# A gate chunk that needs no norm goes first: a convolution block on eight cores

## The chip, the cores and the metric

The kernel runs on the 8 cores of one Trainium2 chip, each with 256 of the 2048 tokens. The metric is the time on the device of the slowest core, in microseconds (us). The engines are named as in the profile: PE (TensorE, its weight loads apart as PEld), DVE (VectorE), ACT (ScalarE), POOL (GpSimd) and SP (SyncE), whose queue issues all DMAs.

## The reference

Of a longer program with one layer (DEPTH is 1), this is what is computed, in float32:

```python
def rmsnorm(x, g):
    y = x * lax.rsqrt(jnp.mean(x * x, axis=-1, keepdims=True) + EPS)
    return y * g

def conformer_conv_mixer(h, w_in, w_dw, b_dw, ln_g, ln_b, w_out):
    a, b, gate = jnp.split(h @ w_in, 3, axis=-1)      # w_in: 1024 x 6144
    v = a * jax.nn.sigmoid(b)
    v = causal_dwconv(v, w_dw) + b_dw                 # 31 taps, 2048 channels
    v = layernorm(v, ln_g, ln_b)
    return (jax.nn.silu(v) * jax.nn.silu(gate)) @ w_out

out = rmsnorm(x + conformer_conv_mixer(rmsnorm(x, norm_g), ...), final_g)
```

The norm of a token is one number, so x times norm_g, multiplied with the gate's columns of w_in, gives the gate but for that number.

## The kernel before

Channels lie on the 128 partitions, tokens run along the free dimension; each core also has 32 tokens ahead of its own, which the convolution needs (T is 288, TOK 256). The work goes by chunks. An input chunk is 128 columns of w_in, 8 blocks of 128 rows (KD is 8): of part A (a), part B (b, goes through a sigmoid) or part G (the gate). `chunk_order` writes their order out: for each of eight pairs of blocks the chunks B, A, B, A, then gates by GATES_AFTER_PAIR, and the remaining gates behind the last pair. Index 0 to 47 are input chunks, 48 to 63 chunks of w_out.

Each engine has an instruction queue of its own and runs it in order; semaphores tie them. SP loads each chunk's weight into one of six slots of w_raw, chunk i + 6 after chunk i's slot is free. A chunk is either full (FULL, plain float32 matmuls on w_raw and h, `L732`) or split: ScalarE copies its high part (`make_hi`, `L364`), VectorE subtracts it for the remainder (`make_lo`, `L493`; for the first seven output chunks GpSimd, `L691`), and TensorE makes three products of the high parts and remainders of weights and h (`L739`). A full chunk holds its slot until its matmuls are done, a split one until its remainder is made. ScalarE and VectorE are LOOK = 3 chunks ahead with this.

At the start TensorE sums the squares of x over the channels (`L710`), GpSimd takes the power -1/2, VectorE spreads it on diagonals, and TensorE's spread matmuls (`L716`) put 1/rms on all partitions in bc_ps. GpSimd has meanwhile multiplied x by norm_g into h (`L668`); VectorE multiplies four pieces of h by bc_ps in place (`L576`), ScalarE copies h_hi (`L424`), VectorE makes h_lo (`L580`).

Then the main loop has a step for each chunk. ScalarE drains the previous chunk's result from PSUM (the sigmoid at `L376`, a gate at `L380`; the first RAW_GATES gates are only copied, and one silu over them follows late, `L447`), splits a weight, and makes products of v with 14 of the 31 taps (`L405`, `L408`), which GpSimd adds (`L681`, `L686`). VectorE makes the other 17 taps (`L537` to `L543`) and merges both (`L514`). How many products and taps belong to each step is planned ahead by `paced`. ScalarE's squares (`L414`) and TensorE's sums of the convolution and its squares (`L757`, `L761`) are put into the loop at SQUARE_STEP and SUM_STEP, which follow from that plan. After the loop ScalarE drains the last gate, squares pair 6, makes the high parts of the output chunks 51 to 54, then the silu of the raw gates and the square of pair 7; the layer norm, the gating, the split of the result y and the output projection (`L790`) follow.

The place where ScalarE and VectorE prepare h:

```python
for i in range(LOOK - 1):
    make_hi(i)
for n in range(X_PIECES):
    act.wait_ge(h_set, n + 1)
    nc.scalar.activation(part(h_hi, n, KX * T), part(h, n, KX * T), ACT.Copy).then_inc(h_hi_set, 1)
make_hi(LOOK - 1)
```

Of the kernel before, what the change touches and what calls it, by code (L numbers as in the profile page):

```python
# [16 lines left out]
P = 128  # L17
# [6 lines left out]
BLOCKS = E // P  # L24
# [12 lines left out]

PART_A, PART_B, PART_G = 0, 1, 2
GATES_AFTER_PAIR = (0, 1, 1, 1, 1, 1, 1, 1)
FULL_CHUNKS = (0,)  # L40
FULL_GATES = tuple(range(6, 16))
ACT_TAPS = 14
DVE_TAPS = TAPS - ACT_TAPS
# [8 lines left out]
MERGE_AT = 8  # L52
Y_GROUPS = [(0, 1), (1, 2)] + [(c, c + 2) for c in range(2, BLOCKS, 2)]
LAST_K = 4


def chunk_order():

    order, gates = [], iter(range(BLOCKS))
    for p in range(PAIRS):  # L60
        for blk in (2 * p, 2 * p + 1):
            order += [(PART_B, blk), (PART_A, blk)]
        order += [(PART_G, next(gates)) for _ in range(GATES_AFTER_PAIR[p])]
    return order + [(PART_G, blk) for blk in gates]
# [6 lines left out]

FULL = [i < N_IN and (i in FULL_CHUNKS or ORDER[i][0] == PART_G and ORDER[i][1] in FULL_GATES) for i in range(N_ALL)]

RAW_GATES = sum(GATES_AFTER_PAIR[:PAIRS - 1])


def nth_split(i):
# [88 lines left out]
def conv_block_kernel(nc, xT, x_rows, ident_in, vec_in, w_dw, final_g, w_in, w_out, out):  # L166
# [4 lines left out]
    with ctx:  # L171
# [3 lines left out]
        def place(name, cols, dtype, at=None):  # L175

            if at is None:
                at = used[0]
                used[0] = at + 4 * cols
            return nc.alloc_sbuf_tensor_at(name, [P, cols], dtype, offset=at)  # L180

        act_at = used[0]
        x_sb = place("x_sb", KD * T, f32)
        h = place("h", KD * T, f32)
        h_hi = place("h_hi", KD * T, f32r)
        h_lo = place("h_lo", KD * T, f32r)
        w_raw = place("w_raw", RAW * D, f32)
# [19 lines left out]
        stat = place("stat", 64, f32)  # L207
        assert used[0] <= 229344, used[0]

        x_sq = place("x_sq", KD * T, f32, c_at)  # L210
        x_sum = place("x_sum", T, f32, prod_at)
        y_hi = place("y_hi", BLOCKS * TOK, f32r, act_at)
# [56 lines left out]
        x_gained, h_set, h_hi_set, h_lo_set = sem("x_gained"), sem("h_set"), sem("h_hi_set"), sem("h_lo_set")  # L269
        hi_set, lo_set, lo_set_pool, mm_done = sem("hi_set"), sem("lo_set"), sem("lo_set_pool"), sem("mm_done")  # L270
        sig_ready, v_ready, gate_ready, raw_silu = sem("sig_ready"), sem("v_ready"), sem("gate_ready"), sem("raw_silu")
        prod_ready, pool_added, tap_done = sem("prod_ready"), sem("pool_added"), sem("tap_done")
        conv_done, shift_bc, shift_set, centered = sem("conv_done"), sem("shift_bc"), sem("shift_set"), sem("centered")
        squared, square_used, mean_sq = sem("squared"), sem("square_used"), sem("mean_sq")
# [83 lines left out]
        def _(act):  # L358
# [58 lines left out]
            for n in range(X_PIECES):  # L417
                act.wait_ge(x_in[n], 16)
                nc.scalar.activation(part(x_sq, n, KX * T), part(x_sb, n, KX * T), ACT.Square).then_inc(x_squared, 1)
            for i in range(LOOK - 1):  # L420
                make_hi(i)
            for n in range(X_PIECES):
                act.wait_ge(h_set, n + 1)
                nc.scalar.activation(part(h_hi, n, KX * T), part(h, n, KX * T), ACT.Copy).then_inc(h_hi_set, 1)  # L424
            make_hi(LOOK - 1)
            act.wait_ge(wdw_in, 16)
            for i in range(N_IN):
                if i:
# [15 lines left out]
                make_hi(i)  # L444

            act.wait_ge(gate_ready, RAW_GATES)
            nc.scalar.activation(gate[:, 0:RAW_GATES * TOK], gate[:, 0:RAW_GATES * TOK], ACT.Silu).then_inc(raw_silu, 1)  # L447
            square(PAIRS - 1)
            act.wait_ge(square_used, PAIRS)
# [37 lines left out]
        def _(dve):  # L487
# [77 lines left out]
            for n in range(X_COLS):  # L565
                nc.vector.tensor_scalar(diag[0:XC, n * XC:(n + 1) * XC], ident[0:XC, 0:XC], x_r[:, n:n + 1], None,
                                        op0=ALU.mult).then_inc(x_diag, 1)
            make_lo(0)
            make_lo(1)

            dve.wait_ge(x_bc, 1)
            for n in range(X_PIECES + 1):
                if n < X_PIECES:
                    dve.wait_ge(x_gained, KX * (n + 1))
                    piece = part(h, n, KX * T).rearrange("p (k t) -> p k t", t=T)
                    nc.vector.tensor_tensor(piece, piece, bc_ps[:, 0:T].unsqueeze(1).broadcast_to([P, KX, T]), ALU.mult)\  # L576
                      .then_inc(h_set, 1)
                if n:
                    dve.wait_ge(h_hi_set, n)
                    nc.vector.tensor_tensor(part(h_lo, n - 1, KX * T), part(h, n - 1, KX * T),  # L580
                                            part(h_hi, n - 1, KX * T).bitcast(f32), ALU.subtract).then_inc(h_lo_set, 1)
            for i in range(2, LOOK):
                make_lo(i)
            dve.wait_ge(wdw_in, 16)
            for i in range(N_IN):
                if i:
                    glu(i - 1)
                make_lo(i + LOOK)
                conv_steps(DVE_UNTIL[i - 1] if i else 0, DVE_UNTIL[i])
            conv_steps(DVE_UNTIL[N_IN - 1], len(CONV))  # L590
# [71 lines left out]
        @block.gpsimd  # L662
        def _(pool):
            pool.wait_ge(vec_in_sem, 16)
            for k in range(KD):
                if k % KX == 0:
                    pool.wait_ge(x_in[k // KX], 16)
                nc.gpsimd.tensor_scalar(part(h, k, T), part(x_sb, k, T), nrm[:, k:k + 1], 1.0,  # L668
                                        op0=ALU.mult, op1=ALU.mult).then_inc(x_gained, 1)
            pool.wait_ge(const_set, 1)  # L670
            pool.wait_ge(x_eps_set, 1)
            nc.gpsimd.tensor_tensor(x_r, x_eps, half4[0:XC, 0:X_COLS], ALU.pow).then_inc(x_rstd, 1)
            for p in range(PAIRS):
                for j in range(1, ADDS):
                    for side in range(2):
                        total = part(pacc, (2 * p + side) % PACC, 2 * TOK)
                        pool.wait_ge(prod_ready, 2 * ACT_TAPS * p + 4 * j + 2 * side + 2)
                        if j > 1:
                            pool.wait_ge(pool_added, adds_through(p, j - 1, side))
                        fill = 2 * (ADDS - 1) * p + 2 * (j - 1) + side  # L680
                        nc.gpsimd.tensor_tensor(total, total, part(prod, fill % PROD, 2 * TOK), ALU.add)\  # L681
                          .then_inc(pool_added, 1)
                for side in range(2):
                    total = part(pacc, (2 * p + side) % PACC, 2 * TOK)
                    pool.wait_ge(pool_added, adds_through(p, ADDS - 1, side))
                    nc.gpsimd.tensor_tensor(total[:, 0:TOK], total[:, 0:TOK], total[:, TOK:2 * TOK], ALU.add)\  # L686
                      .then_inc(pool_added, 1)
            def make_lo(i):
                slot = nth_split(i) % SPLIT
                pool.wait_ge(hi_set, nth_split(i) + 1)  # L690
                nc.gpsimd.tensor_tensor(part(w_lo, slot, D), part(w_raw, i % RAW, D),  # L691
                                        part(w_hi, slot, D).bitcast(f32), ALU.subtract).then_inc(lo_set_pool, 1)

            for k in POOL_LO[:POOL_LO_FIRST]:
                make_lo(N_IN + k)
            pool.wait_ge(v_eps_set, 1)
            nc.gpsimd.tensor_tensor(v_r, v_eps, half4[:, 0:TILES], ALU.pow).then_inc(v_rstd, 1)
            for k in POOL_LO[POOL_LO_FIRST:]:
                make_lo(N_IN + k)
            for t in range(TILES):  # L700
                pool.wait_ge(row_eps_set, t + 1)
                nc.gpsimd.tensor_tensor(row_r[:, t:t + 1], row_eps[:, t:t + 1], half4[:, 0:1], ALU.pow).then_inc(row_rstd, 1)  # L702

        @block.tensor
        def _(pe):
# [5 lines left out]
                                        start=True, stop=True)  # L711
            last.then_inc(x_col, 1)

            pe.wait_ge(x_diag, X_COLS)
            for n in range(X_COLS):
                last = nc.tensor.matmul(bc_ps[:, n * XC:(n + 1) * XC], ones[0:XC, :], diag[0:XC, n * XC:(n + 1) * XC],  # L716
                                        start=True, stop=True)
            last.then_inc(x_bc, 1)

            def project(i):  # L720

                lo = PAD if ORDER[i][0] == PART_G else FIRST
                to = u[i % UBANKS][:, 0:TOK] if lo == PAD else u[i % UBANKS][:, FIRST:T]
                if i >= UBANKS:
                    wait_drained(pe, i - UBANKS)
                if FULL[i]:
                    wait_loaded(pe, i)
                    for k in range(KD):
                        if i == 0 and k % KX == 0:
                            pe.wait_ge(h_set, k // KX + 1)  # L730
                        at = (i % RAW) * D + k * P
                        last = nc.tensor.matmul(to, w_raw[:, at:at + P], hk(h, k, lo), start=k == 0, stop=k == KD - 1)  # L732
                else:
                    wait_lo(pe, i)
                    for k in range(KD):
                        if i == SPLIT_CHUNKS[0] and k % KX == 0:
                            pe.wait_ge(h_lo_set, k // KX + 1)
                        for n, (w, hp) in enumerate(((w_hi, h_hi), (w_hi, h_lo), (w_lo, h_hi))):
                            last = nc.tensor.matmul(to, stationary(w, i, k), hk(hp, k, lo),  # L739
                                                    start=k == 0 and n == 0, stop=k == KD - 1 and n == 2)  # L740
                last.then_inc(mm_done, 1)
# [114 lines left out]
```

## Time and profile before

| | us |
|---|---|
| median of 2 runs | 296.01 (294.96 to 297.06) |
| the profiled execution, its own time | 286.14 |
| span of its slowest core (core 6) | 284.4 |
| spans of the eight cores | 280.3 to 284.4 |
| busy on core 6: PE, DVE, ACT, POOL | 229.9, 226.0, 187.9, 183.1 |

The span runs from the first to the last instruction of a core; 1.7 us of the execution's time lie around it. A busy share is a mean over stages with different limits, so the stages have to be read one by one. Times of the trace are counted from the start of a core's span. A matmul in plain float32 stands as two records, so a full chunk has sixteen.

### The profile page before, as it was taken

The numbers are of one execution on the slowest core, as the hardware profiler recorded it, in microseconds if no ns is written. First come the engines' busy times: TensorE is split into PE (matmuls) and PEld (weight loads), VectorE is DVE, ScalarE is ACT, GpSimd is POOL, SyncE is SP. The second block draws the span as 40 slices with busy tenths as digits, with TensorE's granted clock in tenths as the row PEclk, the third lists the DMA queues.
The fourth block names the chain that finished last, engine by engine and source line by source line (L and its number), as shares of the span: only waits on it lengthen the run. The fifth ranks groups of instructions, "written<-read, shape, count | busy, mean of one in ns | idle before, by whom it ended". The sixth has DMA issues, their size and how long they took to land.

```text
span 284.4 us, 4010 instructions; the slowest of 8 cores (280.3 to 284.4 us)
## 1 busy us (share of the span) xinstructions
PE 229.9 (81%) x1344; PEld 208.8 (73%) x1344; DVE 226.0 (79%) x426; ACT 187.9 (66%) x366; POOL 183.1 (64%) x135
## 2 busy tenths in 40 slices
PE   0169999999896499983999999699980439999991
PEld 0159999999885399982999998588860228888880
DVE  0487589898998897896998999999970599978043
ACT  3338389796986987795997788986255137774021
POOL 2500029999999999999999999999730590000000
PEclk9999999999999599997899999979997558999997
DMA  6964994534453443454354204405457059610003
GB/s 137 290 230 122 260 273 156 150 89 139 145 148 90 137 148 90 136 154 143 78 143 150 74 3 149 148 5 154 139 161 208 0 153 320 211 57 1 0 32 118
DMA packets 11254, 37.98 MB, mean 134 GB/s; under 512 B 1376, under 2 KB 1632, under 8 KB 11232
## 3 DMA queue, kind: packets, MB, share of 16 engines
q1 hardware_dynamic: 11232, 37.71, 44.9%
q8 instruction: 11, 0.18, 0.3%
q14 instruction: 11, 0.09, 0.1%
HBM read 36.66 MB, written 1.05 MB: 133 GB/s over the span
## 4 chain that ended last, share of the span: by engine, by line
issue 33%; PE 31%; POOL 16%; ACT 9%; DMA 5%; DVE 4%; SPq 0%; DVEq 0%; POOLq 0%; ACTq 0%
PE u L790 14%; POOL pacc L681 10%; PE u L732 9%; PE u L739 4%; POOL pacc L686 4%; ACT prod L408 3%; DMA w_raw<-w_out_dram 3%; DMA x_sb<-xT_dram 2%; PE bc_ps L761 1%; ACT w_hi L364 1%; ACT pacc L408 1%; POOL w_lo L691 1%; ACT pacc L405 1%; DVE x_sq L556 1%; DVE conv L618 1%
## 5 line engine op out<-in xcount | busy, mean ns | idle before, releaser
L681 POOL TENSOR_TENSOR pacc<-pacc,prod 128x512 f32<-128x512 f32 x96 | 143.9, 1538 | 26.5 <-ACT prod L408 26.5
L543 DVE SCALAR_TENSOR_TENSOR acc<-v,wdw,acc 128x256 f32<-128x256 f32 x256 | 103.8, 476 | 0.0
L408 ACT ACTIVATE prod<-v,wdw 128x256 f32<-128x256 f32 x192 | 84.0, 500 | 22.3 <-POOL pacc L681 21.9
L739 PE MATMUL u<-h_hi,w_hi 128*128 128x286 f32 (+1 forms) x296 | 89.3, 302 | 1.8 <-DVE w_lo L493 1.7
L739 PE MATMUL u<-h_lo,w_hi 128*128 128x286 f32 (+1 forms) x296 | 87.4, 295 | 0.0
L739 PE MATMUL u<-h_hi,w_lo 128*128 128x286 f32 (+1 forms) x296 | 87.0, 294 | 0.0
L493 DVE TENSOR_TENSOR w_lo<-w_raw,w_hi 128x1024 fp32r<-128x1024 f32 x46 | 65.7, 1433 | 16.7 <-ACT w_hi L364 16.6
L364 ACT ACTIVATE w_hi<-w_raw 128x1024 fp32r<-128x1024 f32 x53 | 55.0, 1049 | 7.2 <-DMA w_raw<-w_out_dram 3.8
L739 PEld LDWEIGHTS u<-h_hi,w_hi 128*128 128x128 f32 x296 | 56.6, 191 | 2.9 <-issue 2.6
L739 PEld LDWEIGHTS u<-h_lo,w_hi 128*128 128x128 f32 x296 | 56.5, 191 | 0.3
L739 PEld LDWEIGHTS u<-h_hi,w_lo 128*128 128x128 f32 x296 | 56.5, 191 | 0.0
L732 PE MATMUL u<-h,w_raw 128*128 128x256 f32 (+1 forms) x176 | 42.6, 405 | 0.9 <-DVE h L576 0.9
L732 PEld LDWEIGHTS u<-h,w_raw 128*128 128x128 f32 x176 | 35.7, 204 | 7.1 <-issue 1.2
L790 PE MATMUL u<-w_hi,y_hi 128*128 128x512 f32 x64 | 26.0, 406 | 5.5 <-DVE y_lo L623 5.5
L702 POOL TENSOR_TENSOR stat<-stat 128x1 f32<-128x1 f32 x2 | 1.1, 550 | 45.1 <-DVE stat L652 45.1
L790 PE MATMUL u<-w_hi,y_lo 128*128 128x512 f32 x64 | 25.7, 402 | 0.0
L790 PE MATMUL u<-w_lo,y_hi 128*128 128x512 f32 x64 | 25.6, 400 | 0.0
L761 PE MATMUL bc_ps<-sq,ones_e 128*128 128x256 f32 x32 | 10.5, 460 | 14.1 <-ACT sq L414 14.0
L761 PEld LDWEIGHTS bc_ps<-sq,ones_e 128*128 128x128 f32 x32 | 6.7, 223 | 16.7 <-ACT sq L414 15.7
L790 PEld LDWEIGHTS u<-w_hi,y_hi 128*128 128x128 f32 x64 | 12.5, 196 | 8.4 <-issue 5.8
L691 POOL TENSOR_TENSOR w_lo<-w_raw,w_hi 128x1024 fp32r<-128x1024 f32 x7 | 16.8, 2411 | 2.9 <-ACT w_hi L364 2.8
L686 POOL TENSOR_TENSOR pacc<-pacc 128x256 f32<-128x256 f32 x16 | 15.4, 988 | 0.0
(64 smaller groups left out, 189.6 us busy)
## 6 DMA issues: line engine op xcount, KB each, us to landing
w_raw<-w_in_dram SPq DMA_DIRECT2D x48, 512.0 KB, 4.0
w_raw<-w_out_dram SPq DMA_DIRECT2D x16, 512.0 KB, 4.4
x_sb<-xT_dram SPq DMA_DIRECT2D x4, 288.0 KB, 5.9
rows<-x_rows_dram SPq DMA_DIRECT2D x2, 512.0 KB, 9.4
out_dram<-rows SPq DMA_DIRECT2D x4, 256.0 KB, 2.1
fin_g<-final_g_dram SPq DMA_DIRECT2D x1, 512.0 KB, 8.0
wdw<-w_dw_dram SPq DMA_DIRECT2D x1, 248.0 KB, 9.6
ident<-ident_dram SPq DMA_DIRECT2D x1, 64.0 KB, 8.7
```

The lines of the kernel that those rows point to most:

```text
L364: nc.scalar.activation(part(w_hi, nth_split(i) % SPLIT, D), part(w_raw, i % RAW, D), ACT.Copy)\
L405: nc.scalar.activation(dst, tap(c, k), ACT.Identity, scale=weight(c, k), bias=bdw[:, c:c + 1])\
L408: nc.scalar.activation(dst, tap(c, k), ACT.Copy, scale=weight(c, k)).then_inc(prod_ready, 1)
L493: nc.vector.tensor_tensor(part(w_lo, slot, D), part(w_raw, i % RAW, D), part(w_hi, slot, D).bitcast(f32), ALU.subtract).then_inc(lo_set, 1)
L543: nc.vector.scalar_tensor_tensor(out=a, in0=tap(c, k), scalar=weight(c, k), in1=a, op0=ALU.mult, op1=ALU.add)\
L681: nc.gpsimd.tensor_tensor(total, total, part(prod, fill % PROD, 2 * TOK), ALU.add)\
L686: nc.gpsimd.tensor_tensor(total[:, 0:TOK], total[:, 0:TOK], total[:, TOK:2 * TOK], ALU.add)\
L691: nc.gpsimd.tensor_tensor(part(w_lo, slot, D), part(w_raw, i % RAW, D), part(w_hi, slot, D).bitcast(f32), ALU.subtract).then_inc(lo_set_po ...
L732: last = nc.tensor.matmul(to, w_raw[:, at:at + P], hk(h, k, lo), start=k == 0, stop=k == KD - 1)
L739: last = nc.tensor.matmul(to, stationary(w, i, k), hk(hp, k, lo), start=k == 0 and n == 0, stop=k == KD - 1 and n == 2)
L761: last = nc.tensor.matmul(sq_bc, ones_e[:, :], part(sq, 2 * (p % SQ) + side, TOK), start=False, stop=p == PAIRS - 1 and side == 1, skip_gr ...
L790: last = nc.tensor.matmul(u[2 * t + b][:, :], yp[:, k * TOK + t * P:k * TOK + (t + 1) * P], w[:, at:at + BANK], start=k == 0 and n == 0, s ...
```

## The change

Gate 0 becomes chunk 0, ahead of pair 0, and is a full chunk, as B of block 0 still is. It is computed from x times norm_g (now the tile xg), and when its result is drained, VectorE multiplies it by 1/rms from bc_ps. The spread matmuls stand inside that chunk, ahead of its fourth block. VectorE's multiply writes h to the place of x. ScalarE makes the high parts of chunks 0 to 2 (the first two are full, so of chunk 2 alone) ahead of its copies of h, VectorE the remainders of 0 to 2 ahead of its multiplies. The gates behind the last pair become eight instead of nine, the gates that are only copied seven instead of six.

```diff
-FULL_CHUNKS = (0,)
+FULL_CHUNKS = (0, 1)
+X_BC_K = 3
...
-    order, gates = [], iter(range(BLOCKS))
+    order, gates = [(PART_G, 0)], iter(range(1, BLOCKS))
...
-RAW_GATES = sum(GATES_AFTER_PAIR[:PAIRS - 1])
+RAW_GATES = 1 + sum(GATES_AFTER_PAIR[:PAIRS - 1])
...
-        h = place("h", KD * T, f32)
+        xg = place("xg", KD * T, f32)
...
+        h = place("h", KD * T, f32, act_at)
...
-            for i in range(LOOK - 1):
+            for i in range(LOOK):
                 make_hi(i)
             for n in range(X_PIECES):
                 act.wait_ge(h_set, n + 1)
                 nc.scalar.activation(part(h_hi, n, KX * T), part(h, n, KX * T), ACT.Copy).then_inc(h_hi_set, 1)
-            make_hi(LOOK - 1)
...
             act.wait_ge(gate_ready, RAW_GATES)
+            act.wait_ge(first_gate, 1)
...
-            make_lo(0)
-            make_lo(1)
+            for i in range(LOOK):
+                make_lo(i)
...
-                    piece = part(h, n, KX * T).rearrange("p (k t) -> p k t", t=T)
-                    nc.vector.tensor_tensor(piece, piece, bc_ps[:, 0:T].unsqueeze(1).broadcast_to([P, KX, T]), ALU.mult)\
+                    to, piece = (part(t, n, KX * T).rearrange("p (k t) -> p k t", t=T) for t in (h, xg))
+                    nc.vector.tensor_tensor(to, piece, bc_ps[:, 0:T].unsqueeze(1).broadcast_to([P, KX, T]), ALU.mult)\
...
-            for i in range(2, LOOK):
-                make_lo(i)
...
+                if i == 2:
+                    dve.wait_ge(gate_ready, 1)
+                    nc.vector.tensor_tensor(part(gate, 0, TOK), part(gate, 0, TOK), bc_ps[:, PAD:T], ALU.mult)\
+                      .then_inc(first_gate, 1)
...
-                nc.gpsimd.tensor_scalar(part(h, k, T), part(x_sb, k, T), nrm[:, k:k + 1], 1.0,
+                nc.gpsimd.tensor_scalar(part(xg, k, T), part(x_sb, k, T), nrm[:, k:k + 1], 1.0,
...
-                        if i == 0 and k % KX == 0:
+                        if i == 0:
+                            if k == X_BC_K:
+                                spread_x_rstd()
+                            pe.wait_ge(x_gained, k + 1)
+                        if i == 1 and k % KX == 0:
                             pe.wait_ge(h_set, k // KX + 1)
                         at = (i % RAW) * D + k * P
-                        last = nc.tensor.matmul(to, w_raw[:, at:at + P], hk(h, k, lo), start=k == 0, stop=k == KD - 1)
+                        last = nc.tensor.matmul(to, w_raw[:, at:at + P], hk(h if i else xg, k, lo),
+                                                start=k == 0, stop=k == KD - 1)
```

`spread_x_rstd` holds the wait for the diagonals and the spread matmuls, unchanged.

## Rows read from the trace of the kernel before

**Rows 1.** Spans and clocks of the cores: the slowest one.

```profile
core 6: 284.4 us, clock 0.928
```

**Rows 2.** Chain of waits, core 6: start, length (us), engine, tile, line.

```profile
18.05 5.91 PE u L732 x16
23.96 12.75 PE u L739 x96
...
185.31 15.50 PE u L732 x64
...
202.54 3.47 PE u L732 x16
...
232.17 40.50 PE u L790 x168
```

**Rows 3.** Costliest groups: busy, mean ns | idle before, what ended it.

```profile
L681 POOL TENSOR_TENSOR pacc<-pacc,prod 128x512 f32<-128x512 f32 x96 | 143.9, 1538 | 26.5 <-ACT prod L408 26.5
```

**Rows 4.** Timeline of ScalarE, core 6: start, length, instruction, [idle before].

```profile
181.12 2.49 ACT L408 ACTIVATE prod<-v,wdw 128x256 f32<-128x256 f32 x6
183.51 0.62 ACT L414 ACTIVATE sq<-conv 128x512 f32<-128x512 f32 x1
...
209.48 0.38 ACT L380 ACTIVATE gate<-u 128x256 f32<-128x256 f32 x1 [2.13 <-PE u L732]
...
217.12 1.06 ACT L364 ACTIVATE w_hi<-w_raw 128x1024 fp32r<-128x1024 f32 x1 [1.86 <-DMA w_raw<-w_out_dram]
218.08 1.47 ACT L447 ACTIVATE gate<-gate 128x1536 f32<-128x1536 f32 x1
219.45 0.61 ACT L414 ACTIVATE sq<-conv 128x512 f32<-128x512 f32 x1
```

**Rows 5.** Timeline of VectorE, core 6: the last two merges.

```profile
210.51 0.74 DVE L514 TENSOR_TENSOR conv<-acc,pacc 128x256 f32<-128x256 f32 x2
```

**Rows 6.** Timeline of all engines at the start, core 6.

```profile
12.42 1.09 PE L710 MATMUL col_ps<-ones,x_sum 128*96 128x1 f32 x6 [12.42 <-DVE x_sum L559]
...
13.68 1.06 ACT L364 ACTIVATE w_hi<-w_raw 128x1024 fp32r<-128x1024 f32 x1 [3.36 <-DMA w_raw<-w_in_dram]
...
15.38 1.22 DVE L493 TENSOR_TENSOR w_lo<-w_raw,w_hi 128x1024 fp32r<-128x1024 f32 x1
...
15.52 1.59 PE L716 MATMUL bc_ps<-diag,ones 96*128 96x96 f32 x6 [2.00 <-DVE diag L566]
17.14 1.42 DVE L576 TENSOR_TENSOR h<-h,bc_ps 128x576 f32<-128x576 f32 x2 [0.55 <-PE bc_ps L716]
...
20.66 0.75 DVE L576 TENSOR_TENSOR h<-h,bc_ps 128x576 f32<-128x576 f32 x1
```

**Rows 7.** The load of the third input weight, core 6: issue, time to landing.

```profile
L332 SPq DMA_DIRECT2D w_raw<-w_in_dram x1: 667/667/667, 5.7 to 5.7; - x1
...
DMA to landing us min/median/max: 10.2/10.2/10.2
```

**Rows 8.** Full chunk's matmuls by stretch, core 6: length, PE, PEld busy, PEclk, DMA.

```profile
18.00:21.50 3.50, 3.45 (x7) 2.51 (x8) 1.00 0.27 102
21.50:23.60 2.10, 2.10 (x10) 1.63 (x8) 1.00 0.00 0
```

**Rows 9.** Chain of waits, core 1: the first full chunk.

```profile
17.69 7.09 PE u L732 x16
```

**Rows 10.** The load of the third input weight, core 7: time to landing.

```profile
DMA to landing us min/median/max: 11.3/11.3/11.3
```

**Rows 11.** GpSimd's adds, 41 to 60 and 165 to 200 us: min/median/max ns.

```profile
L681 POOL TENSOR_TENSOR pacc<-pacc,prod x12: 1292/1309/2302, 40.7 to 59.5; 128x512 f32<-128x512 f32 x12
...
L681 POOL TENSOR_TENSOR pacc<-pacc,prod x25: 1265/1285/1303, 164.9 to 197.2; 128x512 f32<-128x512 f32 x25
```

**Rows 12.** Timeline of ScalarE, core 0: last gate's drain, high part of 54.

```profile
207.48 0.38 ACT L380 ACTIVATE gate<-u 128x256 f32<-128x256 f32 x1 [2.12 <-PE u L732]
...
212.44 1.06 ACT L364 ACTIVATE w_hi<-w_raw 128x1024 fp32r<-128x1024 f32 x1 [0.23 <-DMA w_raw<-w_out_dram]
```

More of the change, by code:

```diff
@@ L271, in conv_block_kernel @@
         sig_ready, v_ready, gate_ready, raw_silu = sem("sig_ready"), sem("v_ready"), sem("gate_ready"), sem("raw_silu")
+        first_gate = sem("first_gate")
         prod_ready, pool_added, tap_done = sem("prod_ready"), sem("pool_added"), sem("tap_done")
@@ L712, in _, with spread_x_rstd @@
             last.then_inc(x_col, 1)
[L714 to L718, printed above, removed]
+            def spread_x_rstd():
+                pe.wait_ge(x_diag, X_COLS)
+                for n in range(X_COLS):
+                    last = nc.tensor.matmul(bc_ps[:, n * XC:(n + 1) * XC], ones[0:XC, :], diag[0:XC, n * XC:(n + 1) * XC],
+                                            start=True, stop=True)
+                last.then_inc(x_bc, 1)
             def project(i):
```

## Prediction

> **What bounds the kernel now.** I read the cores first: core 6 is the slowest [rows 1], and all times below are its own, from the start of its span, unless another core is named. The chain of waits, followed in order of time, shows three stretches [rows 2]. At the start TensorE is on the path: the chunk of block 0's sigmoid part (B0) runs from 18.05 to 23.96 us and the split chunks follow without a gap. From about 41 us the path is GpSimd's: its 96 adds idle 26.5 us in all, and that is the wait ahead of the first of them [rows 3]; from then on they stand end to end. At the end TensorE is on the path again: four gate chunks from 185.31, and the last but one from 202.54 at 3.47 us; the last gate is drained at 209.48 [rows 2, 4].
>
> What follows the last gate is the point of the case. ScalarE cannot go on to the rest, because the weights' high parts of output chunks 51 to 54 stand in its queue ahead of the gates' silu and the last square. The weights of chunk 53 go to the slot of chunk 47, the last gate, so their load is issued when that gate is done, and 54 is behind it in SP's queue. ScalarE reaches the high part of 54 at 217.12, after 1.86 us of idling on its DMA, and the silu at 218.08 [rows 4]. The convolution was ready long before: VectorE's last two merges start at 210.51 and last 0.74 [rows 5]. So the end of the last gate on TensorE sets the rest, with 219.45 - 211.25 = 8.2 us between the last merge and the square that uses it [rows 4, 5]. An earlier end of the gates is worth its full size up to that slack.
>
> **The change part by part, and the sum.** *The order.* G0 becomes chunk 0, every other chunk up to the last pair stands one place later, and eight gates instead of nine stand behind the last pair. I worked the hand-written lists through with the new order: the step after which TensorE adds the sums of pair 4 goes from 41 to 42, pair 5 from 45 to 46, with 48 chunks in both. So five chunks instead of six lie between the square of pair 4 and the end of the gates. TensorE now waits for that square: it starts at 183.51, and TensorE's chunks begin again at 185.31 [rows 2, 4]. A gate of 16 records takes 3.47 us [rows 2]: **-3.47**. In the stretch before, chunk for chunk the same kinds follow the same squares, one place later; only gate 6 is now a full chunk in the place of a split one.
>
> *The start.* Chunk 0 needs no norm, so TensorE may begin it when its six column sums are over, at 13.5 [rows 6]. That is idle time today: the diagonals make the spread matmuls wait until 15.52, and B0 starts at 18.05 [rows 2, 6]. But chunks 1 and 2 are now B0 and A0, and A0's weight is the third to be loaded, not the second. ScalarE's split of A0 stands ahead of its copies of h, and VectorE's remainder of A0 stands **ahead of the multiply that makes h**. Whoever needs h waits for that: B0, h_hi, h_lo and every chunk. The third weight lands at 5.7 + 10.2 = 15.9 [rows 7]; plus 1.06 for the high part and 1.22 for the remainder [rows 6] is 18.2, where h starts at 17.14 today: 1.1 later. The last piece of h would be done at 20.66 + 0.75 + 1.1 = 22.5 [rows 6].
>
> What TensorE makes of this depends on its clock. Sixteen weight loads belong to B0: eight start in the first 3.5 us, eight in the next 2.1, with a granted clock written as 1.00 in both [rows 8]; I take the records, which say half speed (1.2 GHz) until 21.5 and full speed (2.4) after, following the work that began at 15.52. At full speed a record of a gate takes 3.47/16 = 0.217 us and one of B0, with 286 columns for 256, 0.242; slow ones twice that. G0: six slow records from 13.5 to 16.1, the spread matmuls 1.6 to 17.7 (x_bc 0.6 later than now, still ahead of 18.2), then ten records: 2.2 us if fast, 4.3 if slow, to 19.9 or 22.0. Then B0, 3.9 at full speed: 23.8, or 25.9. By h alone it could end at 22.5 + four records = 23.5. Today the next chunk begins at about 23.6, where the second stretch ends [rows 8]. So the delay of all that follows is 0 to 2.3. On core 1 B0 takes 7.09 today and ends 0.8 later than on core 6 [rows 9]; a clock that rises early would give it back: a bound of -0.9. On core 7 the third weight takes 11.3 instead of 10.2 [rows 10], 16.8, and h alone gives 23.5 + 0.9. I take **+0.4**, between these two, nearer to the fast clock because TensorE would have been at work since 12.42 without the two gaps that it has today; ends -0.9 and +2.3.
>
> "The default state is throttled, and activity releases the throttle": so the Trainium skill, TensorE: Matmul & The Clock Gate, section "What's actually happening". By that rule G0's matmuls in the idle stretch bring the rise forward and the start costs about 0.2; were the rise tied to the time at which it comes today, it would cost 2.3. The rise in B0 agrees with the rule; no row here shows it with work begun at 13.5.
>
> *GpSimd.* Between 41 and 60 us, where VectorE makes remainders of weights, an add takes up to 2.30; between 165 and 200, where it makes none, 1.29 and never over 1.30 [rows 11]. Split chunks become one fewer (G6 is full, at step 34), so one long add becomes a short one: 2.30 - 1.29 = **-1.0** on a chain without gaps; bounds -1.0 and 0, if the remainders just fall elsewhere. *ScalarE before the square of pair 4.* By the new list 208 products instead of 206 stand ahead of it; six take 2.49 today [rows 4], so two are **+0.8**. Their slots of prod are free by then, so they wait for nothing. *The silu* of the raw gates covers seven blocks: 1.47 x 7/6, **+0.24** [rows 4]. *The loads.* Today the load of 52 is still under way when 53 starts; now the sums of pair 5 (1.7 us) lie between. On core 0 the way from the last drain to the high part of 54 is 212.44 - 207.48 = 5.0, on core 6 it is 7.6 [rows 4, 12]. I take **-0.3**; bounds 0 and -2.7.
>
> At no cost: the copy of G0 (0.38 by any gate drain [rows 4]) falls where ScalarE waits for TensorE; VectorE's new multiply of 128x256 at step 2, under 0.75 by the multiply of h with more than twice as many elements [rows 6], waits for a copy that ScalarE makes before the split of chunk 4, which VectorE needs anyway. If that cover were gone, 0.4 + 0.7 would come on the start. SP moves nothing but the third chunk's load; load 6 now follows G0 instead of B0, earlier. POOL's eight gains write elsewhere at the same cost.
>
> Sum: +0.4 - 1.0 + 0.8 - 3.47 + 0.24 - 0.3 = **-3.3**, that is 286.14 - 3.3 = 282.8 for the profiled execution (span 284.4 and 1.7 around it). The median of the runs shown, 296.01, is 9.9 above that execution; I apply the difference to it: **292.7**. With every term at its high end, -0.1 (295.9); at its low end, -7.0 (289.0). About 2% (5.9 us) is what a measurement of this kernel can tell from no change.
>
> **The rivals.** *A, the clock rises no earlier.* G0 holds TensorE at half speed until 22 and B0 comes after: +1.9 on my start, -1.4 in all, 294.6. For it: the slow records run to 21.5 today; against it: TensorE's work begins two microseconds earlier and has no gap. *B, slower: the third weight lands late.* h hangs on one DMA through two engines' queues. Each microsecond of landing after 15.9 is one of the whole kernel; from 15.9 + 3.3 = 19.2 the gain is gone, and at 22 the time is 298.8. Against it: core 6 and core 7 land it at 15.9 and 16.8, with the same bytes ahead of it as after the change [rows 7, 10]. *C, more: the loads of 53 and 54 no longer meet others.* All cores at core 0's 5.0: -2.4 more, 290.3. Against it: the load of 54 still stands behind 53. *D, the last gate isn't the end.* If the squares or the shift come as much later as TensorE has gained, its tail keeps its length: 0.4 - 1.0 + 0.8 + 0.24 = 0.4 slower, 296.4. For it: TensorE goes on at 185.31 only when ScalarE has squared [rows 2, 4]; against it: the squares hang on GpSimd, which nothing here delays but the start.
>
> **How the numbers follow.** Forecast 292.7 (its own range 291.3 to 294.3) 0.58, A 0.15, B 0.05, C 0.12, D 0.10. The range of 289.0 to 296.5 takes in all but B, and what the runs scatter by (294.96 to 297.06) may carry some of D past it. Faster by over 2%, below 290.1: half of C and the low tail of the forecast, 0.12; slower by over 2%, above 301.9: the far end of B, 0.03; the rest, 0.85, within 2%.
>
> **What would show it.** In the profile after: G0's records from about 13.5; h first at 18.2 or later, behind the remainder of A0; B0 over at 23.5 to 24.4, and GpSimd's first add at 40.7 + 0.4; the square of pair 4 at about 184 and the last gate drained some 3.2 earlier than at 209.48; still an idle of ScalarE on the load of 54 ahead of the silu. I am wrong if the first add comes over 2 us later (A or B), if the last drain doesn't move (D), or if the silu moves but the output projection does not.

## The result, and the profile after

Measured beside the kernel before: 289.88 us in the median of 11 executions (282.83 to 291.63) against 295.17 of 10 (294.26 to 301.13), and a ratio of 0.9595 with a 95% interval of [0.9511, 0.9678]. The profiled execution took 282.98 us, where that of the kernel before took 286.14; my sum gave 282.8 for it. The ratio rests on the two executions of 282.8 and 283.0, since those with a lower clock on one die (cores 0 to 3 or 4 to 7) are left out where the same kernel has others, and sets them against executions of the kernel before at 294 to 297, none of which ran like its profiled one.

So there are two differences: 3.2 us between the profiled executions, which is 1.1%, and 12 us in the ratio. The profile explains the first; the second needed experiments.

The slowest core is now core 4. Its mean granted clock, the share of TensorE's full clock that it was given, is nearly that of the slowest before (0.928 [rows 1]):

```profile
core 4: 281.2 us, clock 0.927
```

The chain of waits of the changed kernel, core 4 (start, length in us, engine, tile, line), answers to [rows 2]:

```profile
185.42 15.50 PE u L743 x64
...
202.65 3.47 PE u L743 x16
206.51 7.29 DMA w_raw<-w_out_dram
...
214.78 1.68 ACT gate L450
...
229.08 40.41 PE u L802 x168
```

Four gates, the sums of pair 5, then **one** gate of 3.47 us where the kernel before had two. The DMA that follows is still in the chain, and what lies behind it is as long as before: 40.41 us for the same 168 matmuls, 40.50 there. The timeline of ScalarE, core 4, which answers to [rows 4]:

```profile
180.83 2.89 ACT L411 ACTIVATE prod<-v,wdw 128x256 f32<-128x256 f32 x7
183.62 0.62 ACT L417 ACTIVATE sq<-conv 128x512 f32<-128x512 f32 x1
...
206.14 0.38 ACT L383 ACTIVATE gate<-u 128x256 f32<-128x256 f32 x1 [3.85 <-PE u L743]
...
213.82 1.06 ACT L367 ACTIVATE w_hi<-w_raw 128x1024 fp32r<-128x1024 f32 x1 [1.43 <-DMA w_raw<-w_out_dram]
214.78 1.68 ACT L450 ACTIVATE gate<-gate 128x1792 f32<-128x1792 f32 x1
216.37 0.61 ACT L417 ACTIVATE sq<-conv 128x512 f32<-128x512 f32 x1
```

Read the distances. From the square of pair 4 to the last drain: 206.14 - 183.62 = 22.5 us, 26.0 before. From there to the high part of chunk 54: 7.7, 7.6 before. From the last square to the end of the span: 64.8, 64.9 before. One distance has changed, by a gate.

The start, all engines, core 4, answers to [rows 6, 8]:

```profile
13.11 2.91 PE L743 MATMUL u<-xg,w_raw 128*128 128x256 f32 x6
...
15.80 1.43 PE L723 MATMUL bc_ps<-diag,ones 96*128 96x96 f32 x6
16.25 1.06 ACT L367 ACTIVATE w_hi<-w_raw 128x1024 fp32r<-128x1024 f32 x1 [5.73 <-DMA w_raw<-w_in_dram]
...
17.03 3.04 PE L743 MATMUL u<-xg,w_raw 128*128 128x256 f32 x10
17.34 1.22 DVE L496 TENSOR_TENSOR w_lo<-w_raw,w_hi 128x1024 fp32r<-128x1024 f32 x1 [2.15 <-ACT w_hi L367]
18.48 1.41 DVE L579 TENSOR_TENSOR h<-xg,bc_ps 128x576 f32<-128x576 f32 x2
...
19.91 4.12 PE L743 MATMUL u<-h,w_raw 128*128 128x286 f32 x16
...
21.99 0.75 DVE L579 TENSOR_TENSOR h<-xg,bc_ps 128x576 f32<-128x576 f32 x1
```

G0's first six records take 2.91 us in what was idle time; VectorE waits 2.15 us for A0's high part and then makes the remainder ahead of h, which starts at 18.48. B0 takes 4.12 us instead of 5.91 [rows 2]: its sixteen records now run at full speed, since the clock has risen during G0's last ten. G0's weight loads on core 4 show it (columns: length, busy time and count of PEld, granted clock, DMA share, GB/s):

```profile
16.88:18.36 1.48, 1.22 (x4) 1.00 1.00 365
18.36:19.60 1.24, 1.10 (x6) 1.00 0.32 129
```

Four loads start in the first 1.5 us and six in the next 1.2, and the records that go with them start 0.43 us apart at first and 0.22 later: half speed (1.2 GHz) until 18.4 and full speed (2.4) after, although the column of the granted clock reads 1.00 in both, as in [rows 8]. GpSimd's first add and its idle ahead of it, core 4, answer to [rows 3, 11]:

```profile
40.66 1.30 POOL L686 TENSOR_TENSOR pacc<-pacc,prod 128x512 f32<-128x512 f32 x1 [26.20 <-ACT prod L411]
```

That is 40.75 in the kernel before. Over the eight cores the first add stands at 40.6 in the mean before and at 40.5 after.

### The profile page after: what moved, and what is told of

The parts are those of the page before. It is cut to its first block, busy times and chain, and to the rows that moved or that the text cites. A ratio compares the mean times of both kernels' runs of the same rounds, so it can differ in the third digit from the quotient of the medians.

```text
span 281.2 us, 3994 instructions; the slowest of 8 cores (277.0 to 281.2 us)
## 1 busy us (share of the span) xinstructions
PE 230.3 (82%) x1336; PEld 208.8 (74%) x1336; DVE 224.0 (80%) x426; ACT 187.2 (67%) x365; POOL 181.9 (65%) x135
## 4 chain that ended last, share of the span: by engine, by line
PE 32%; issue 29%; POOL 15%; ACT 14%; DMA 5%; DVE 3%; SPq 1%; DVEq 0%; POOLq 0%; ACTq 0%
PE u L802 14%; POOL pacc L686 10%; PE u L743 10%; ACT prod L411 6%; PE u L751 4%; POOL pacc L691 4%; DMA w_raw<-w_out_dram 3%; DMA x_sb<-xT_dram 3%; ACT w_hi L367 2%; PE bc_ps L773 1%; ACT sq L417 1%; ACT pacc L408 1%; ACT pacc L411 1%; DVE conv L623 1%; ACT gate L450 1%
## 5 line engine op out<-in xcount | busy, mean ns | idle before, releaser
L751 PE MATMUL u<-h_hi,w_hi 128*128 128x286 f32 (+1 forms) x288 | 86.9, 302 | 1.8 <-DVE w_lo L496 1.7
L751 PE MATMUL u<-h_lo,w_hi 128*128 128x286 f32 (+1 forms) x288 | 85.0, 295 | 0.0
L751 PE MATMUL u<-h_hi,w_lo 128*128 128x286 f32 (+1 forms) x288 | 84.9, 295 | 0.0
L496 DVE TENSOR_TENSOR w_lo<-w_raw,w_hi 128x1024 fp32r<-128x1024 f32 x45 | 63.5, 1417 | 18.5 <-ACT w_hi L367 18.5
L751 PEld LDWEIGHTS u<-h_hi,w_hi 128*128 128x128 f32 x288 | 55.2, 192 | 2.9 <-issue 2.6
L751 PEld LDWEIGHTS u<-h_lo,w_hi 128*128 128x128 f32 x288 | 55.0, 191 | 0.3
L751 PEld LDWEIGHTS u<-h_hi,w_lo 128*128 128x128 f32 x288 | 55.0, 191 | 0.0
L743 PE MATMUL u<-h,w_raw 128*128 128x256 f32 (+1 forms) x176 | 41.0, 393 | 0.0
L743 PEld LDWEIGHTS u<-h,w_raw 128*128 128x128 f32 x176 | 34.4, 197 | 5.5 <-DVE h L579 0.3
L802 PEld LDWEIGHTS u<-w_hi,y_lo 128*128 128x128 f32 x64 | 12.6, 197 | 2.7
```

The source lines that it names most:

```text
L496: nc.vector.tensor_tensor(part(w_lo, slot, D), part(w_raw, i % RAW, D), part(w_hi, slot, D).bitcast(f32), ALU.subtract).then_inc(lo_set, 1)
L743: last = nc.tensor.matmul(to, w_raw[:, at:at + P], hk(h if i else xg, k, lo), start=k == 0, stop=k == KD - 1)
L802: last = nc.tensor.matmul(u[2 * t + b][:, :], yp[:, k * TOK + t * P:k * TOK + (t + 1) * P], w[:, at:at + BANK], start=k == 0 and n == 0, s ...
```

## The experiments

The theory after the result: the change is worth some 3 us, by its own terms, at either clock; the rest of the ratio is TensorE's granted clock, which differs between executions of one kernel. The rival: the change is worth 4%, and the two profiled executions mislead.

**The changed kernel again, twice, on two other chips.** The kernel is as it was.

> The changed kernel once more, beside the kernel before on the same chip. Theory: the change is worth 3.2 us (286.14 to 282.98 in the two profiled executions), a term of the end of the gates, so executions of both kernels at like granted clocks differ by 2.5 to 4 us, a ratio of 0.986 to 0.991. Rival: it is worth what the first ratio says, 4%, some 11 us; then the kernel before stays near 295 in every execution at like clocks while this one is near 283, and the profiled execution of 286.14 was an exception.

Measured: 290.40 us against 293.31 of the kernel before, ratio 0.9886, [0.9847, 0.9924]. All eight cores of its profile have a mean granted clock of 0.84 to 0.85.

> The changed kernel beside the next one and the kernel before, for their first adds on one chip. Theory: against the kernel before 2 to 4 us less at like granted clocks, whatever the clock (0.986 to 0.992); the first add of GpSimd within 0.7 us of that of the kernel before. Rival: at the clocks of this chip the ratio leaves 0.98 to 0.995.

Measured: 291.53 against 294.78, ratio 0.9898, [0.9852, 0.9944], with clocks of 0.83 to 0.86. Two ratios at like clocks, both 1.0 to 1.1% below one, and 282.98/286.14 = 0.989 is the same figure at 0.93. The rival falls. The first adds stand at 41.8 and 41.6 in the mean of the eight cores. The kernel before itself was not profiled on these two chips, but a version of it with the same start was, on the first of them and at 0.84 to 0.85 (the moved high parts below): there the first add stands at 41.3. So in these profiles the start costs about 0.5 us, within the 0.7 of the second expectation.

**The kernel before again.** The kernel is as it was.

> The kernel before, profiled once more. Theory: what lies between 286.1 (first profiled execution) and 293 to 296 (its other executions) is TensorE's clock; where the records show a mean granted clock of about 0.84 on all cores instead of 0.93, the execution is 292 to 296, a warm gate takes over 4 us instead of 3.47, and the chain shows TensorE where it showed GpSimd. Rival: the clock is not what makes it; then an execution at about 0.84 is near 286, or one at 0.93 near 294.

Measured: 293.83 in the profile, and the cores tell the story within one execution (spans and mean clocks):

```profile
core 1: 279.7 us, clock 0.934
core 2: 292.0 us, clock 0.886
```

Cores 0, 1, 4 and 5 are like core 1, cores 2, 3, 6 and 7 like core 2 (0.885 to 0.889, spans 290.8 to 292.0). The timeline of TensorE on core 1 and on core 2 shows the last two gates, 32 records:

```profile
199.78 7.07 PE L732 MATMUL u<-h,w_raw 128*128 128x256 f32 x32
```

```profile
203.14 8.58 PE L732 MATMUL u<-h,w_raw 128*128 128x256 f32 x32
```

and the output projection by stretch (columns: length, busy time and count of PE, PEld, DVE, ACT, POOL, then granted clock, DMA share, GB/s), core 1 and then core 2:

```profile
240.00:280.00 40.00, 33.42 (x148) 27.34 (x146) 21.86 (x30) 14.56 (x25) 1.10 (x2) 0.96 0.15 51
```

```profile
240.00:280.00 40.00, 40.00 (x154) 33.33 (x153) 23.43 (x30) 16.93 (x26) 0.00 (x0) 0.81 0.20 69
```

A gate takes 3.5 us at a granted clock of 1.00 and 4.3 at 0.81, and core 2 is still in the projection at 280 us, when core 1 has ended. Beside it, the timed executions of the kernel before on this chip fall into two groups: three at 284.9 to 285.2, with all eight cores at 0.928 or more, and twenty at 291.8 to 300.9, each with two to six cores lower. The changed kernel's executions in the first measurement divide in the same way: 282.8 and 283.0 with all cores at 0.926 or more, and 289.2 and over with two to six cores lower. The rival, that the clock is not what makes it, falls; the expected form (all cores at 0.84) was another, since here half of the cores were low, and the slowest of them sets the time.

The Trainium skill, TensorE: Matmul & The Clock Gate, section "Seeing it yourself", tells of a peak-current limiter that takes a whole die to 13/16 of the clock, 1.95 GHz, once three of its cores run dense matmuls. The level agrees with the 0.81 here. The extent does not: cores 0 and 1 of the first die kept 1.00 while 2 and 3 had 0.81. Nor does the condition: in the profiled execution of 286.14 us no core was at 0.81 at any time, with the same matmuls on all eight. The measurement decides.

**The order alone.** Gate 0 stays chunk 0 and full, but is computed from h:

```diff
-                        if i == 0:
-                            if k == X_BC_K:
-                                spread_x_rstd()
-                            pe.wait_ge(x_gained, k + 1)
-                        if i == 1 and k % KX == 0:
-                            pe.wait_ge(h_set, k // KX + 1)
+                        if i == 0:
+                            if k == 0:
+                                spread_x_rstd()
+                            if k % KX == 0:
+                                pe.wait_ge(h_set, k // KX + 1)
...
-                        last = nc.tensor.matmul(to, w_raw[:, at:at + P], hk(h if i else xg, k, lo),
+                        last = nc.tensor.matmul(to, w_raw[:, at:at + P], hk(h, k, lo),
```

(and no multiply of the result).

> The changed order of chunks alone: gate 0 is still chunk 0 and full, but computed from h, after the spread matmuls, with no multiply of its result. Theory: the gate then stands behind h in front of B0 and pushes all that follows back by 3 to 4 us at the start, which uses up the 3.5 us of one gate less behind the last pair; profiled execution 285.5 to 287.5, the first add of GpSimd at 43.5 to 45. Rival: it is the shorter tail alone that counts and the start has slack; then 282.5 to 284.

Measured: 295.36 against 293.31 before (1.0071, [1.0042, 1.01]) and 290.40 of the changed kernel beside it: 5.0 us more. Two rows of core 2, from the timelines of TensorE and of GpSimd:

```profile
18.38 10.60 PE L737 MATMUL u<-h,w_raw 128*128 128x256 f32 x32 [1.20 <-DVE h L578]
```

```profile
47.07 1.29 POOL L681 TENSOR_TENSOR pacc<-pacc,prod 128x512 f32<-128x512 f32 x1 [32.33 <-ACT prod L411]
```

G0 and B0 together take 10.6 us behind h, and the first add comes at 47.1, later than I expected (43.5 to 45): G0's records start 0.43 us apart until 24.5, which is half speed, and B0's 0.24. In the mean of the cores the first add is at 46.9, in the changed kernel beside it at 41.8. One gate fewer at the end doesn't pay for a gate in front of everything. The two executions were compared at clocks of 0.83 to 0.85 on all cores.

**The idle stretch given up.** The spread matmuls ahead of the whole first gate:

```diff
-X_BC_K = 3
+X_BC_K = 0
```

> The changed kernel with the spread matmuls ahead of the whole first gate (X_BC_K = 0), so that TensorE idles until the diagonals are there. Theory: six records of the gate, 2.6 us at half speed, leave the idle stretch and stand in front of B0, and the clock rises later; B0 ends 2 to 4 us later and the execution is 2 to 4 us longer than the changed kernel beside it (292.5 to 294.5 if that is 290.4), most of the gain gone. Rival: h, which waits for the weight of A0, sets the start; then under 1 us.

Measured: 284.92, and a ratio of 0.9991 to the kernel before, [0.9965, 1.0017], both taken at 284 to 286: the gain is gone. The timeline of TensorE, core 3:

```profile
15.47 1.56 PE L723 MATMUL bc_ps<-diag,ones 96*128 96x96 f32 x6 [2.09 <-DVE diag L569]
16.82 4.86 PE L743 MATMUL u<-xg,w_raw 128*128 128x256 f32 x16
21.52 4.02 PE L743 MATMUL u<-h,w_raw 128*128 128x286 f32 x16
```

TensorE idles 2.09 us for the diagonals again, and B0 starts at 21.52 instead of 19.91, although h was ready at 17.16. The first add stands at 42.1 in the mean of the eight cores. In the mean B0 ends 1.6 us later than in the changed kernel, a little less than I expected. The changed kernel did not run on this chip; its two executions with all cores at 0.93, 282.8 and 283.0, are 2.0 us shorter, the lower end of what I expected. That h sets the start here falls.

**The wait for the last loads taken off the path**, in both kernels. In ScalarE's queue the high parts of output chunks 53 and 54 move behind the diagonals of the layer norm:

```diff
-            for i in range(N_IN + LOOK, EARLY):
+            for i in range(N_IN + LOOK, N_IN + LOOK + 2):
                 make_hi(i)
...
             for t in range(TILES):
                 nc.scalar.activation(diag[:, t * P:(t + 1) * P], ident[:, :], ACT.Copy, scale=v_r[:, t:t + 1])\
                   .then_inc(v_diag, 1)
+            for i in range(N_IN + LOOK + 2, EARLY):
+                make_hi(i)
```

> The kernel before, with the high parts of output chunks 53 and 54 moved in ScalarE's queue behind the diagonals of the layer norm, so that the silu of the raw gates and the last square no longer wait for loads issued after the last gate. Theory: the path from the last gate on hangs on that queue; the last square comes some 5 us earlier after the last gate's drain (about 4.4 us instead of 10), and the profiled execution is 280.5 to 283 instead of 286.1. Rival: the path after the gates hangs on the convolution or on TensorE's sums; then the square moves by under 1.5 us and the execution stays at 285 or over.

> The same move in the changed kernel. Theory: it gains the same 4 to 5.5 us, 277.5 to 279.5 in the profiled execution, and keeps the 3 us ahead of the kernel before with the same move, as the drain of the last gate and the silu still come after the last merge. Rival: without the wait for loads the last merge on VectorE (209.4 us) binds; then the gain of the change shrinks to 1 us or less between the two kernels with the move.

Measured, on one chip with the first of the repeats above: 287.29 in the kernel before (ratio 0.9777, [0.974, 0.9815]) and 284.79 in the changed one (0.9696, [0.966, 0.9733]), 6.0 and 5.6 us below the same kernels without the move. The figures in the expectations hold for a clock of 0.93; here it was 0.84 to 0.86, so I compare differences. Timelines of ScalarE and VectorE, first of the kernel before with the move, core 6:

```profile
215.16 0.38 ACT L380 ACTIVATE gate<-u 128x256 f32<-128x256 f32 x1 [2.38 <-PE u L734]
...
217.86 1.47 ACT L447 ACTIVATE gate<-gate 128x1536 f32<-128x1536 f32 x1
219.23 0.62 ACT L414 ACTIVATE sq<-conv 128x512 f32<-128x512 f32 x1
```

```profile
213.53 0.75 DVE L516 TENSOR_TENSOR conv<-acc,pacc 128x256 f32<-128x256 f32 x2
```

and of the changed kernel with the move, core 2:

```profile
213.16 0.38 ACT L383 ACTIVATE gate<-u 128x256 f32<-128x256 f32 x1 [4.97 <-PE u L745]
...
215.85 1.68 ACT L450 ACTIVATE gate<-gate 128x1792 f32<-128x1792 f32 x1
217.43 0.62 ACT L417 ACTIVATE sq<-conv 128x512 f32<-128x512 f32 x1
```

```profile
212.67 0.74 DVE L519 TENSOR_TENSOR conv<-acc,pacc 128x256 f32<-128x256 f32 x2
```

On these cores, the slowest, the last square follows the last drain by 4.1 and 4.3 us, instead of 10.0 and 10.2 in the first two profiles, as the theory has it. In both, the silu still starts after the last merge, so at these clocks the gate's end remains the bound and the change keeps 2.5 of its 2.9 us; the rival of 1 us or less falls here. At 0.93 this pair did not run.

**The third weight earlier**: in SP's queue the load of A0 ahead of the taps' weights.

```diff
             load_w(1)
+            load_w(2)
             sp.dma_start(wdw[:, :], w_dw).then_inc(wdw_in, 16)
-            for i in range(2, N_ALL - LAST_K):
+            for i in range(3, N_ALL - LAST_K):
```

> The changed kernel with the load of the third weight (A0) ahead of the taps' weights in SP's queue. Theory: h starts 0.5 to 1 us earlier, but B0 ends no earlier, as TensorE itself has no gap there; under 0.5 us in the whole. Rival: h sets the start, each microsecond of landing is one of the whole; 0.7 to 1.2 us faster than the changed kernel.

Measured: 284.60 (282.31 to 290.44), ratio to the kernel before 0.9954, [0.9891, 1.0018]; against the changed kernel it is inconclusive, as that one did not run on this chip. What can be compared is the start of the next kernel, which has the old order of loads and was profiled beside it. Core 4 of this one, VectorE and GpSimd:

```profile
17.13 1.41 DVE L580 TENSOR_TENSOR h<-xg,bc_ps 128x576 f32<-128x576 f32 x2
```

```profile
39.30 1.30 POOL L687 TENSOR_TENSOR pacc<-pacc,prod 128x512 f32<-128x512 f32 x1 [25.27 <-ACT prod L412]
```

and of the next kernel:

```profile
17.99 1.41 DVE L581 TENSOR_TENSOR h<-xg,bc_ps 128x576 f32<-128x576 f32 x2
```

```profile
40.69 1.29 POOL L688 TENSOR_TENSOR pacc<-pacc,prod 128x512 f32<-128x512 f32 x1 [26.45 <-ACT prod L411]
```

Over cores 2 to 7, at 0.93 to 0.94, h starts 0.9 us earlier here, and the first add is at 39.6 against 40.3: 0.7 us, the rival's figure and not mine. In the next kernel B0 ends 0.9 us, four records, after the last piece of h on four of these six cores, so on most of them h holds the start. The whole gains less than that: the two executions of this run with all cores at 0.93 took 282.31 and 282.79, those of the changed kernel in the first measurement 282.83 and 282.98.

**The rest of the queue at the end put in order.** The silu of the raw gates ahead of the last gate's drain, the last square behind it, and the high parts of 51 to 54 in ScalarE's later waits:

```diff
+            act.wait_ge(gate_ready, RAW_GATES)
+            act.wait_ge(first_gate, 1)
+            nc.scalar.activation(gate[:, 0:RAW_GATES * TOK], gate[:, 0:RAW_GATES * TOK], ACT.Silu).then_inc(raw_silu, 1)
             drain(N_IN - 1)
...
             square(PAIRS - 1)
+            make_hi(N_IN + LOOK)
             act.wait_ge(square_used, PAIRS)
...
+            for i in range(N_IN + LOOK + 1, N_IN + LOOK + 3):
+                make_hi(i)
...
+            for i in range(N_IN + LOOK + 3, EARLY):
+                make_hi(i)
```

> The changed kernel with the silu of the raw gates ahead of the last gate's drain in ScalarE's queue, the last square right behind that drain, and the high parts of output chunks 51 to 54 spread over ScalarE's waits behind it. Theory: the last square follows the last drain by under 1 us instead of 4.2 with chunks 53 and 54 moved alone, and TensorE's own sums bind; 1.5 to 2.5 us faster than that kernel, 282.3 to 283.5 where that one is 284.8. Rival: something behind the square (the remainders on GpSimd, the swish) gives it back; within 1 us of 284.8.

Measured: 282.77 (281.95 to 285.00), ratio 0.9895, [0.9852, 0.9937], to executions of the kernel before at about 285. Its profile had cores 0 and 1 at 0.84 to 0.85 (spans 279.9 and 280.1) and the other six at 0.94 (273.2 to 276.0), so neither the time nor the ratio compares like clocks, and the comparison with 284.8 from another chip says nothing. What the profile does show is a new bound. ScalarE and VectorE, core 4, at 0.943:

```profile
204.47 0.38 ACT L383 ACTIVATE gate<-u 128x256 f32<-128x256 f32 x1 [2.27 <-PE u L745]
...
210.23 0.63 ACT L417 ACTIVATE sq<-conv 128x512 f32<-128x512 f32 x1 [4.86 <-DVE conv L519]
```

```profile
209.45 0.74 DVE L519 TENSOR_TENSOR conv<-acc,pacc 128x256 f32<-128x256 f32 x2
```

On cores 2 to 7 the last square starts at the end of the last merge and 4 to 7 us after the last drain. With nothing left in ScalarE's queue ahead of the square, the convolution on VectorE ends last at this clock, and an earlier last gate would gain nothing there. How much the order gains at a lower clock, the last kernel tells: this one with the load of A0 ahead too.

> The kernel with the silu and the last square ahead, with the load of A0 ahead of the taps' weights too. If the landing of A0 holds the start, as the first adds of the run with that load alone suggest, h starts 0.5 to 1 us earlier than in the changed kernel, and B0's end and the first add come 0.4 to 1 us earlier with it. If TensorE itself holds the start, as the earlier expectation had it, under 0.3. The whole is 5.5 to 8 us faster than the changed kernel.

Measured: 282.47, ratio to the kernel before 0.9597, [0.9558, 0.9636]; the changed kernel beside it took 291.53, so 9.1 us less, more than expected. This version beats both. The move of two high parts alone had given 5.6 on another chip at like clocks, so nothing behind the square gives the gain back; the 9.1 belongs to both parts of the edit together. ScalarE, core 5, the slowest:

```profile
209.26 1.69 ACT L443 ACTIVATE gate<-gate 128x1792 f32<-128x1792 f32 x1
214.34 0.38 ACT L384 ACTIVATE gate<-u 128x256 f32<-128x256 f32 x1 [3.39 <-PE u L746]
214.62 1.14 ACT L418 ACTIVATE sq<-conv 128x512 f32<-128x512 f32 x2
```

The silu is hidden ahead of the drain, and both last squares stand right behind it. The first add, though, is at 41.6 in the mean of the eight cores, as in the changed kernel beside it, although h starts at 17.0 to 17.6 instead of 17.2 to 18.2, in the mean 0.4 us earlier. TensorE began G0 0.3 us later here than in the changed kernel beside it and B0 no earlier (19.1 in both), so in this execution the earlier load gave nothing at the start. Whether the clock or the scatter of single profiles makes the two answers on A0 differ is not shown.

## Why the prediction was right, and where it was wrong

**What bounds the end** was right. The last gate moved by 3.34 us (209.48 to 206.14), and the silu, the last square and the output projection moved with it; taking the wait for the loads away by itself gave 5.6 to 6.0 us in either kernel.

**The tail, -3.47**: measured -3.45 from the square of pair 4 to the last drain; rival D did not come.

**The start, +0.4**: measured 0.0 in the mean first add of the first two profiles, and 0.5 on the chip of the repeat at 0.84 to 0.85, so the term lies within what the start varies by. Each part came as worked out: A0's remainder ahead of h, h at 18.48 (18.2 forecast), the last piece at 22.7 (22.5), B0 over at about 23.6. The clock rose before B0, so rival A did not come: full speed from 18.4 on core 4, when TensorE had been at work since 12.15 without a gap, where core 6 before had it from 21.5 [rows 8]. That agrees with the Trainium skill, TensorE: Matmul & The Clock Gate, section "What's actually happening", by which work releases the throttle. The cores differ: on cores 1 and 3, where B0 ended latest before, the first add came 1.2 and 0.4 us earlier, near the bound that I had from core 1; on the other six it moved by between 0.9 earlier and 1.0 later, and the mean came to nothing. Rival B, the landing of the third weight, did not decide: 15.3 to 16.3 us on the eight cores.

**GpSimd, -1.0**: from the first add to the end of its chain 159.1 us before (core 6) and 158.0 after (core 4). **ScalarE, +0.8**: the 208 products instead of 206 came as worked out, but the stretch from GpSimd's add at 159.90 (158.75 after), where the path passes to ScalarE, to the square of pair 4 grew by 1.2. The square came 143.0 after the first add instead of 142.8: the two terms together gave +0.2, not -0.2. **The silu, +0.24**: 1.68 against 1.47. **The loads, -0.3**: the way to the high part of 54 did not shorten, 7.7 against 7.6, so this term was zero; rival C did not come. The profile's span is 3.2 us shorter, for -3.3 in the sum. That it is so close is partly luck: the start came out 0.4 below its term, ScalarE 0.4 and the loads 0.3 above theirs.

**The step that failed** is the last one of the working: "The median of the runs shown, 296.01, is 9.9 above that execution; I apply the difference to it: 292.7". I took the 9.9 us for something that every execution carries. It is TensorE's clock: dense stretches at 0.81 instead of 1.00 on some of the cores, which lengthen the gates by 0.8 us each and the projection by several, in most executions of either kernel and not in all. The kernel before had both kinds on one chip, 285 and 294. So the time after could have been 283 as well as 290, the range of 289.0 to 296.5 left the lower one out, and a chance of 0.12 for more than 2% counted none of this. The 12 us of the ratio are 3.2 of the change and, as far as is known, some 9 of the clock: the cores' clocks in those ten executions of the kernel before are not on record, but wherever they are, its executions at 291.8 and over all had cores at a lower clock. That the first measurement met all eight cores at 0.93 with the changed kernel alone, and so gave 4%, counts as chance here: no run shows that the change brings the higher clock. At like clocks the change is worth what the sum said: 0.989 in the two profiles, 0.9886 and 0.9898 in the repeats, 282.8/286.14 = 0.988 forecast.

Why the granted clock is 1.00 in one execution and 0.81 in another, and whether this kernel meets the higher one more often, is not shown: the changed kernel had 2 executions of 11 at 283 in the first measurement and none of 12 in the two repeats. On the chip where the kernel before had all cores at 0.93 in 3 of 27, the version with the spread matmuls first had it in 9 of 12, the one with A0's load ahead in 2 of 12, and the one with the reordered end in none of 6.

## What to carry to other kernels

Work that needs no late value is worth moving into an idle stretch only with the value divided out: the same order with the norm still in front cost 5 us. When a chunk leaves the end of an engine's queue, look at what the next engine has queued behind it; here five microseconds of waiting for loads stood ahead of an operation that needed none of them. And when a profiled execution and the timed ones differ by 3%, find out which clock each ran at before a difference is carried from one to the other.

## What the runs showed of the hardware

TensorE was granted 0.81 in the dense stretches of some executions, on pairs of cores (2, 3 and 6, 7 in one, 0 and 1 alone in another, all eight in others), with 1.00 on their neighbours in the same stretch; a gate of sixteen records takes 4.3 us instead of 3.5 there. As the slowest core sets the time, two such cores are enough: the kernel before took 285 us with all eight cores at 0.93, and 291.8 or more with two to six of them lower.
